# Moving two more modulation parts from TensorE into two feed-forward passes

## The chip, the cores and the metric

The kernel runs on one core of a Trainium2 chip. It is one launch. The metric is the device time of that launch in microseconds (us), the median of three runs. Engines are named as in the profile: PE is TensorE, DVE is VectorE, ACT is ScalarE, POOL is GpSimd and SP is SyncE, which issues most of the DMAs.

## The reference

Two blocks run one after the other on 256 tokens of width 1024, all in float32. The first block (depth 2) is, per layer, a SwiGLU feed-forward pass, a mixing, and a second SwiGLU pass. The second block (depth 2) works on the result `x` and on a context of 256 further tokens. It shifts and scales its activations by a modulation, and that modulation is all that this change is about:

```python
silu_c = jax.nn.silu(c)
silu_cc = jax.nn.silu(c_ctx)
for l in range(DEPTH):
    sh1, sc1, g1, sh2, sc2, g2 = jnp.split((silu_c @ w_mod[l] + b_mod[l])[:, None, :], 6, axis=-1)
    csh1, csc1, cg1, csh2, csc2, cg2 = jnp.split(silu_cc @ w_mod[l] + b_mod[l], 6, axis=-1)
    ...
    if not last:
        ...   # only here the context's g1, sh2, sc2, g2 are used
```

`w_mod` is 2 x 1024 x 6144. Per layer it gives six parts (shift, scale, gate, twice) of 1024 columns. Layer 0 needs each part for `x` and for the context. Layer 1 needs parts 0 and 1 for both, and parts 2 to 5 for `x` alone. The modulation depends on `c` and `c_ctx` only, so it can be worked out at any time before the second block.

The mixing of the first block holds a state-space branch (16 heads, worked as 8 pairs), a top-64 selection over index logits, an attention of 8 heads, and projections in and out.

## The kernel before

**Passes.** Block 1 has four feed-forward passes, called pass 1 to pass 4 here; in the code they are numbered 0 to 3. Pass 1 and 2 belong to layer 0, with mixing 1 between them; pass 3 and 4 to layer 1, with mixing 2 between them. A pass has 22 "in" pieces and 12 "out" pieces of weights. A piece is 1024 x 256 (1 MB) and comes by one DMA of SP into one of six ring slots. The order of every engine is written out by hand: each engine walks through its own list, in order, and waits on semaphores.

**One piece of a pass.** To keep float32 precision each weight piece is split into an upper part (a copy by ACT, `split_up`, L1329) and a lower part (weight minus upper, by DVE, `split_low`, L2769), three pieces ahead of PE. PE then makes 16 products with the upper part (L2084) and 16 with the lower part (L2088) into a pair of PSUM banks; two pairs are used in turn. DVE sums the two halves of each bank (L2893), which frees the pair. Each two pieces (a gate piece and an up piece) give one chunk of the hidden activation: POOL scales the gate (L1073), ACT takes its Silu (L1378), POOL scales it again (L1075), DVE multiplies gate and up (L2911), and later ACT and DVE split that chunk into upper and lower halves (L1357, L2793).

**Modulation in the mixing.** 16 modulation pieces per layer go through the ring, unsplit. For each, PE runs 8 matmuls with a 32-column stationary side that hold the Silu of `c` and `c_ctx` (L2380), and ACT copies the result out (L1431). After each four pieces a "turn" follows: eight 128 x 128 transposes on PE (L2389) and a DVE reduction into `mod` (L3179). `MOD_AT` says into which slots of the mixing each piece is put, `QKV_AT` does so for the 12 query, key and value items, `mix_fills` adds the turns. Slots are ("logit", 0 to 7), then ("head", 0 to 15) and then ("unit", 0 to 7). A head pair takes two head slots: PE broadcasts a row (L2463), DVE builds the pair's decay exponents (L3296), ACT takes the exponential (L1636), DVE scales it (L3281), PE multiplies (L2477), and DVE evicts and gates the result (L3306, L3241). In the same pair DVE runs one round of the top-64 selection. `QKV_SPLIT_AT` and `UP_SPLIT_AT` say at which slots DVE and ACT split the query, key and value pieces (L839, L1244). PE's `form1_a` for a pair of items waits until both of the pair's pieces are split.

**Modulation in passes.** Four parts of layer 1 (2 to 5, for `x` alone) are not computed by PE. They are summed by DVE in pass 2 and 3: `SUMMED_GROUPS` names pass, phase and part. Per part SP loads eight tiles of 128 x 1024 (0.5 MB each) into two buffers; DVE multiplies each by its column of the Silu and adds it to `mod_sum` (L2868 the first, L2871 the other seven), after "in" pieces 2, 4, ..., 16 or after the first eight "out" pieces. Then PE turns the sum with eight transposes into two PSUM banks (L2096, after "in" piece 18 or "out" piece 9) and DVE reduces these (L2877, two instructions, at "in" piece 20 or "out" piece 10).

**Units.** After the heads come the 8 attention units. ACT's `y_up` (L1625) copies half of the state-space result; `y_up(1)` stands in ACT's list behind the exponential of unit 0.

**Start of a mixing.** PE's first item needs the normalised activation column by column (`h_ready`); the last two columns come from DVE (L2728) after the last residual additions of the pass (L2946).

Of the kernel before, what the change touches and what calls it, by code (L numbers as in the profile page):

```python
# [16 lines left out]
ALU = mybir.AluOpType  # L17
# [56 lines left out]
MOD_PIECES = 16  # L74
MOD_TURNS = MOD_PIECES // 4
# [23 lines left out]
SUMMED_GROUPS = [(1, "in", 2), (1, "out", 3), (2, "in", 4), (2, "out", 5)]  # L99
# [3 lines left out]
assert DEPTH * MOD_TURNS + len(SUMMED_GROUPS) == DEPTH * MOD_GROUPS  # L103


def mod_group(l, n):
    return divmod(l * MOD_TURNS + n, MOD_GROUPS)


def mix_fills():  # L110
# [3 lines left out]
    for slot in slots:  # L114
        fills = out.setdefault(slot, [])
        if slot in QKV_AT:
            fills.append(("qkv", QKV_AT.index(slot)))
        for n in range(MOD_PIECES):
            if MOD_AT[n] == slot:
                fills.append(("mod", n))  # L120
                if n >= 4 and n % 4 == 1:
                    fills.append(("turn", n // 4 - 1))
        if slot == LAST_TURN_AT:
            fills.append(("turn", MOD_TURNS - 1))
# [304 lines left out]
def program(nc, g, out):  # L429

    with ExitStack() as ctx:
# [205 lines left out]
        mod_sum = mod_rows[1]  # L637
# [280 lines left out]
        def _(sp):  # L918
# [4 lines left out]
            def source(name, i, l):  # L923
# [53 lines left out]
            for j, (n, phase, group) in enumerate(SUMMED_GROUPS):  # L977
                for k, p in enumerate(SUMMED_AT[phase]):
                    summed_after[deferred[n].pos + p + NW - 1] = (KD * j + k, group, k)

            def summed_dma(n, group, k):
# [5 lines left out]
                src = rows(g["w_mod_2"], DEPTH - 1)[:, k, 4 * PC * group:4 * PC * (group + 1)]  # L987
# [218 lines left out]
        def _(act):  # L1206
# [288 lines left out]
            for l in range(DEPTH):  # L1495
# [84 lines left out]
                def take_fills(kind, i):  # L1580
                    qkv_up(kind, i)
                    for what, n in FILLS.get((kind, i), ()):
# [4 lines left out]
                        elif what == "mod":  # L1587
                            take_item(it, [(mod_rows[n // 4 % 2][:, PC * (n % 4):PC * (n % 4 + 1)],
# [67 lines left out]
                for i in range(ATT_H + 3):  # L1656
# [7 lines left out]
                    if i == 0:  # L1664
# [298 lines left out]
        def _(pe):  # L1963
# [126 lines left out]
            def summed_turn(n, p):  # L2090

                for j, (at, phase, _) in enumerate(SUMMED_GROUPS):
                    if at == n and SUMMED_TURN[phase] == p:
                        pe.wait_ge(summed_used, KD * (j + 1))
                        for c in range(8):
                            mm = pe.transpose(M[2 + c // 4][:, 128 * (c % 4):128 * (c % 4 + 1)],  # L2096
                                              mod_sum[:, 128 * c:128 * (c + 1)], ident[:, :])
# [215 lines left out]
            for l in range(DEPTH):  # L2313
# [55 lines left out]
                def fill(kind, i):  # L2369

                    for what, n in FILLS.get((kind, i), ()):
# [11 lines left out]
                        else:  # L2383
                            evicted(pe, items + FILL_ITEM["mod", 4 * n + 3])
# [3 lines left out]
                            for c in range(8):  # L2388
# [279 lines left out]
        def _(dve):  # L2668
# [188 lines left out]
            def summed_chunk(n, p):  # L2857

                for j, (at, phase, group) in enumerate(SUMMED_GROUPS):
                    if at == n and p in SUMMED_AT[phase]:  # L2860
# [3 lines left out]
                        total = mod_sum.rearrange("p (c t) -> p c t", c=4)  # L2864
                        if k == 0:
                            if j:
                                dve.wait_ge(summed_turned, j)
                            ins = dve.tensor_scalar(total, summed_w[i % 2], cc[:, k, 0:1], None, ALU.mult)  # L2868
                        else:
                            dve.wait_ge(summed_used, i)  # L2870
                            ins = dve.scalar_tensor_tensor(out=total, in0=summed_w[i % 2], scalar=cc[:, k, 0:1],  # L2871
                                                           in1=total, op0=ALU.mult, op1=ALU.add)
                        ins.then_inc(summed_used, 1)
                    if at == n and SUMMED_REDUCE[phase] == p:
                        dve.wait_ge(summed_turned, j + 1)
                        for b in range(2):
# [803 lines left out]
```

## Time and profile before

| | us |
|---|---|
| median of 3 runs (2615.91 to 2617.48) | 2617.22 |
| the profiled execution, its own time | 2615.82 |
| its span, first to last instruction | 2614.0 |
| PE busy | 2577.3 (99%) |
| PE weight loads busy | 2233.7 (85%) |
| DVE busy | 1978.4 (76%) |
| ACT busy | 1266.1 (48%) |
| POOL busy | 597.7 (23%) |

All times of rows are from the start of the span. Pass 1 runs from 13 to 202 us, mixing 1 to 453, pass 2 to 640, pass 3 to 827, mixing 2 to 1080, pass 4 to 1267; the rest is block 2. An engine that is 99% busy leaves little to gain from waits. What is left is the work it does, and the few places where it does wait. A timeline row gives start, length, engine, line, operation and, in brackets, how long the engine sat idle before it and what ended that. The next row's start is often earlier than start plus length, since instructions are pipelined; prices are read from start to start.

### The profile page before, as it was taken

What the parts mean: (1) busy time and instruction counts of PE and PEld (TensorE: products, weight loads), DVE (VectorE), ACT (ScalarE), POOL (GpSimd) and SP (SyncE); (2) the same over time, 40 slices, a digit from 0 to 9 for tenths busy, and PEclk for the clock granted to TensorE, in tenths of its full rate; (3) what the DMA queues carried; (4) which work ended last, traced back from release to release, by engine and by line L of the source; (5) the groups of instructions that cost most, each with busy time, mean ns of one, the idle gap of its engine ahead of it and who ended that gap; (6) DMA issues with size and microseconds to landing.
All of it is one profiled execution on the core that took longest, in us unless ns stands there. A gap on an engine that the chain in (4) does not pass through costs nothing.

```text
span 2614.0 us, 38588 instructions
## 1 busy us (share of the span) xinstructions
PE 2577.3 (99%) x16110; PEld 2233.7 (85%) x16110; DVE 1978.4 (76%) x2586; ACT 1266.1 (48%) x1617; POOL 597.7 (23%) x420
## 2 busy tenths in 40 slices
PE   8999999999999999999999999999999999999998
PEld 7889769888889877988898777788888899888887
DVE  8867686997997677786998645558778779865884
ACT  5545555444444545544423544444444443665543
POOL 3311010330430010232105301124313203411430
PEclk9999999999999999999999999999999999999999
DMA  8565676667766667555233222245565534445653
GB/s 259 180 194 180 202 231 203 220 220 238 242 219 215 204 203 248 166 189 194 81 97 105 75 79 65 65 161 186 177 201 187 183 114 134 121 121 155 225 178 101
DMA packets 430308, 445.47 MB, mean 170 GB/s; under 512 B 13983, under 2 KB 417560, under 8 KB 430134
## 3 DMA queue, kind: packets, MB, share of 16 engines
q1 hardware_dynamic: 426728, 436.80, 52.1%
q0 software_dynamic: 2400, 5.40, 0.9%
q8 instruction: 128, 2.10, 0.3%
q10 hardware_dynamic: 1006, 0.79, 0.1%
q14 instruction: 46, 0.38, 0.1%
HBM read 441.79 MB, written 1.17 MB: 169 GB/s over the span
## 4 chain that ended last, share of the span: by engine, by line
PE 85%; DVE 7%; issue 3%; ACT 3%; DMA 1%; POOL 1%; ACTq 0%; DVEq 0%; POOLq 0%
PE bank L2084 31%; PE bank L2044 24%; PE bank L2088 16%; PE bank L2079 3%; PE bank L2037 3%; PE bank L2619 1%; DVE over_ring L839 1%; DVE R L3418 1%; PE bank L2287 1%; PE bank L2610 1%; DMA bias_na<-rpb_scratch 1%; PE bank L2380 1%; ACT over_uppers L1244 1%; DVE lower L845 1%; DMA ring<-in_w_in 0%
## 5 line engine op out<-in xcount | busy, mean ns | idle before, releaser
L1329 ACT ACTIVATE upper<-ring 128x2048 fp32r<-128x2048 f32 (+1 forms) x237 | 441.7, 1867 | 614.8 <-PE bank L2088 608.3
L2769 DVE TENSOR_TENSOR lower<-ring,upper 128x2048 fp32r<-128x2048 f32 (+1 forms) x237 | 589.0, 2486 | 157.4 <-ACT upper L1329 157.0
L2084 PE MATMUL bank<-h_pair,upper 128*128 128x512 f32 x2464 | 603.3, 392 | 9.2 <-DVE h_pair L2823 4.6
L2084 PEld LDWEIGHTS bank<-h_pair,upper 128*128 128x128 f32 x2464 | 453.9, 189 | 100.4 <-issue 8.8
L2088 PE MATMUL bank<-h_pair,lower 128*128 128x256 f32 x2464 | 337.9, 283 | 0.0
L2044 PE MATMUL bank<-h_up,lower 128*128 128x512 f32 (+1 forms) x1280 | 337.1, 346 | 0.6 <-DVE h_low L2836 0.6
L2088 PEld LDWEIGHTS bank<-h_pair,lower 128*128 128x128 f32 x2464 | 323.5, 191 | 11.3
L2084 PE MATMUL bank<-hid_pair,upper 128*128 128x512 f32 x1232 | 297.5, 392 | 0.0
L2044 PEld LDWEIGHTS bank<-h_up,lower 128*128 128x128 f32 x1280 | 223.6, 189 | 45.9 <-issue 16.5
L2084 PEld LDWEIGHTS bank<-hid_pair,upper 128*128 128x128 f32 x1232 | 225.7, 188 | 43.2
L1075 POOL TENSOR_TENSOR A<-A 128x512 f32<-128x512 f32 x77 | 182.1, 2364 | 288.2 <-ACT A L1378 288.2
L845 DVE TENSOR_TENSOR lower<-ring,lower 128x2048 fp32r<-128x2048 f32 x70 | 163.9, 2344 | 98.5 <-ACT lower L1252 98.4
L1073 POOL TENSOR_TENSOR A<-A 128x512 f32<-128x512 f32 x77 | 155.0, 2012 | 311.7 <-DVE A L2893 180.9
L2044 PE MATMUL bank<-h_low,lower 128*128 128x512 f32 (+1 forms) x640 | 218.8, 342 | 0.0
L1252 ACT ACTIVATE lower<-ring 128x2048 fp32r<-128x2048 f32 x70 | 134.5, 1921 | 119.0 <-DMA ring<-in_w_in 88.4
L2088 PEld LDWEIGHTS bank<-hid_pair,lower 128*128 128x128 f32 x1232 | 159.8, 191 | 7.2
L2088 PE MATMUL bank<-hid_pair,lower 128*128 128x256 f32 x1232 | 162.0, 283 | 0.0
L3418 DVE SCALAR_TENSOR_TENSOR R<-R,params 128x512 f32<-128x512 f32 (+1 forms) x240 | 153.9, 706 | 0.6
L2037 PE MATMUL bank<-over_uppers,h_pair 128*128 128x512 f32 x448 | 140.5, 395 | 4.4 <-DVE over_ring L839 4.4
L1051 POOL TENSOR_TENSOR G<-G 128x512 f32<-128x512 f32 x24 | 44.9, 1871 | 394.3 <-ACT G L1342 268.3
L2044 PEld LDWEIGHTS bank<-h_low,lower 128*128 128x128 f32 x640 | 121.3, 190 | 12.7
L839 DVE TENSOR_TENSOR lower<-ring,upper 128x2048 fp32r<-128x2048 f32 (+1 forms) x38 | 84.9, 2234 | 53.6 <-ACT upper L1244 53.6
(394 smaller groups left out, 4324.1 us busy)
## 6 DMA issues: line engine op xcount, KB each, us to landing
ring<-in_w_ffn_in SPq DMA_DIRECT2D x153, 1024.0 KB, 5.1
ring<-in_w_ffn_out SPq DMA_DIRECT2D x56, 1024.0 KB, 5.1
ring<-in_w_mix_in SPq DMA_DIRECT2D x48, 1024.0 KB, 5.4
ring<-in_w_in SPq DMA_DIRECT2D x42, 1024.0 KB, 5.4
ring<-in_w_mod SPq DMA_DIRECT2D x32, 1024.0 KB, 5.4
ring<-in_w_ffn_out SPq DMA_DIRECT2D x28, 768.0 KB, 4.4
ring<-in_w_mix_out SPq DMA_DIRECT2D x16, 1024.0 KB, 8.1
xT<-in_w_mod SPq DMA_DIRECT2D x32, 512.0 KB, 6.0
```

What stands on the lines that cost most here:

```text
L839: eng.tensor_tensor(low, weight, up.bitcast(F32), ALU.subtract).then_inc(low1_ready, 1)
L845: eng.tensor_tensor(lowers[piece.slot], slots[piece.slot], uppers2[piece.up].bitcast(F32), ALU.subtract)\
L1073: pool.tensor_tensor(buf, buf, r, ALU.mult).then_inc(gate_scaled, 1)
L1075: pool.tensor_tensor(buf, buf, r, ALU.mult).then_inc(glu_scaled, 1)
L1252: act.activation(uppers2[piece.up], slots[piece.slot], ACT.Copy).then_inc(up2_ready, 1)
L1329: act.activation(f.upper(p)[:, 0:n], slot[:, 0:n], ACT.Copy).then_inc(up_ready, 1)
L2037: mm = pe.matmul(bank[:, :], x_[:, k, tokens], w_, start=k == 0 and n == 0, stop=k == KD - 1 and n == 2)
L2044: mm = pe.matmul(out, w_[:, w_cols], x_, start=first and n == 0, stop=last and n == 2)
L2084: pe.matmul(bank[:, 0:2 * T], up[:, cols], x_pair.rearrange("p e t -> p (e t)"), start=first, stop=False)
L2088: return pe.matmul(bank[:, 0:T], low[:, cols], x_pair[:, 0, :], start=False, stop=last)
L2769: dve.tensor_tensor(f.lower(p)[:, 0:n], slot[:, 0:n], f.upper(p)[:, 0:n].bitcast(F32), ALU.subtract)\
L3418: ins = dve.scalar_tensor_tensor(out=dst, in0=src, scalar=w, in1=dst, op0=ALU.mult, op1=ALU.add)
```

## The change

The diff moves two more parts out of the mixing: part 5 of layer 0, for `x` and context, into the "out" phase of pass 1, and part 1 of layer 1, for `x` and context, into the "in" phase of pass 4. For these, DVE makes two sums per loaded tile, PE turns two times eight blocks, and DVE reduces four banks. The mixings keep 12 pieces a layer instead of 16, with a turn after each three pieces (six transposes). The pieces at head slots 9, 11, 13 and 15 go; the turns now stand at logit slot 7 and units 1, 3 and 4 instead of head slots 7 and 15 and units 2 and 4. Three moves come with it: the split of query, key and value piece 7 on DVE goes from head slot 4 to 3; ACT's copy for piece 11 goes from head slot 10 to 9; `y_up(1)` goes behind unit 1 instead of unit 0. `MIXO_AFTER` is renamed to a slot that stands at the same place of the queue.

```diff
-MOD_PIECES = 16
-MOD_TURNS = MOD_PIECES // 4
+MOD_PIECES = 12
+TURNED = 3
+MOD_TURNS = MOD_PIECES // TURNED
-MOD_AT = [("logit", u) for u in (0, 1, 3, 6, 7)] + [("head", i) for i in (7, 9, 11, 13, 15)] + \
+MOD_AT = [("logit", u) for u in (0, 1, 3, 6, 7)] + [("head", 7)] + \
     [("unit", u) for u in (0, 1, 2, 2, 3, 3)]
-QKV_SPLIT_AT = [("z", 2), ("z", 3), ("logit", 3), ("logit", 5)] + [("head", i) for i in (0, 0, 2, 4, 5, 6, 9, 10)]
-UP_SPLIT_AT = QKV_SPLIT_AT[:1] + [("idxT", 0)] + QKV_SPLIT_AT[2:7] + [("head", 3)] + QKV_SPLIT_AT[8:]
-QKV_AHEAD, MIXO_AFTER = 2.5, ("mod", 9)
+QKV_SPLIT_AT = [("z", 2), ("z", 3), ("logit", 3), ("logit", 5)] + [("head", i) for i in (0, 0, 2, 3, 5, 6, 9, 10)]
+UP_SPLIT_AT = QKV_SPLIT_AT[:1] + [("idxT", 0)] + QKV_SPLIT_AT[2:11] + [("head", 9)]
+QKV_AHEAD, MIXO_AFTER = 2.5, ("qkv", 11)
-SUMMED_GROUPS = [(1, "in", 2), (1, "out", 3), (2, "in", 4), (2, "out", 5)]
+SUMMED_GROUPS = [(0, "out", 0, 5, 2), (1, "in", 1, 2, 1), (1, "out", 1, 3, 1), (2, "in", 1, 4, 1), (2, "out", 1, 5, 1),
+                 (3, "in", 1, 1, 2)]
...
-        mod_sum = mod_rows[1]
+        mod_sum = [mod_rows[1], R[:, 11264:12288]]
...
-                if n == 0:
-                    sp.wait_ge(yssq_filled, 2)
+                if f:
+                    sp.wait_ge(yssq_filled, 2 * ((f + 1) // 2))
...
-                    if i == 0:
+                    if i == 1:
                         y_up(1)
...
+                        for v in range(vectors):
+                            for c in range(8):
+                                mm = pe.transpose(M[2 - 2 * v + c // 4][:, 128 * (c % 4):128 * (c % 4 + 1)],
+                                                  mod_sum[v][:, 128 * c:128 * (c + 1)], ident[:, :])
...
-                            for c in range(8):
+                            for c in range(2 * TURNED):
                                 mm = pe.transpose(bank[c // 4][:, 128 * (c % 4):128 * (c % 4 + 1)],
...
+                        for v in range(vectors):
+                            total, c_col = mod_sum[v].rearrange("p (c t) -> p c t", c=4), cc[:, k, v:v + 1]
+                            if k == 0:
+                                ins = dve.tensor_scalar(total, summed_w[i % 2], c_col, None, ALU.mult)
+                            else:
+                                ins = dve.scalar_tensor_tensor(out=total, in0=summed_w[i % 2], scalar=c_col, in1=total,
+                                                               op0=ALU.mult, op1=ALU.add)
...
+                        for v in range(vectors):
+                            for b in range(2):
+                                dve.tensor_reduce(mod[:, layer, 8 * group + 4 * b:8 * group + 4 * b + 4, v],
+                                                  M[2 - 2 * v + b][:, :].rearrange("p (c j) -> p c j", c=4), AX.X, ALU.add)
```

## Rows read from the trace of the kernel before

**Rows 1.** The page's chain that ended last, shares of the span by engine.

```profile
PE 85%; DVE 7%; issue 3%; ACT 3%; DMA 1%; POOL 1%; ACTq 0%; DVEq 0%; POOLq 0%
```

**Rows 2.** Busy time per stage: stretch, length, then PE, PEld, DVE, ACT, POOL.

```profile
482.10:548.90 66.80, 66.80 (x386) 59.02 (x385) 66.69 (x54) 29.23 (x24) 27.58 (x13) 1.00 0.71 236
1108.50:1175.30 66.80, 66.80 (x386) 59.05 (x385) 55.83 (x49) 29.22 (x24) 25.06 (x12) 1.00 0.58 189
...
151.40:197.30 45.90, 45.90 (x266) 40.54 (x265) 24.86 (x25) 19.93 (x18) 4.01 (x2) 1.00 0.62 195
303.00:383.50 80.50, 78.05 (x447) 59.01 (x447) 67.60 (x152) 38.69 (x44) 9.08 (x12) 1.00 0.65 208
```

**Rows 3.** Timeline of PE in mixing 1, heads and the first units.

```profile
328.60 0.70 PE L2037 MATMUL bank<-over_uppers,h_pair 128*128 128x512 f32 x2 [0.86 <-DVE over_ring L839]
...
340.74 1.07 PE L2380 MATMUL bank<-ring,small 128*32 128x256 f32 x16
341.74 1.09 PE L2389 MATMUL bank<-ident,R 128*128 128x128 f32 x8
342.59 0.48 PE L2463 MATMUL bank<-csT,pick 128*128 128x512 f32 x1
...
359.99 0.70 PE L2037 MATMUL bank<-over_uppers,h_pair 128*128 128x512 f32 x2 [1.31 <-DVE over_ring L839]
...
381.46 2.00 PE L2441 MATMUL bank<-xT,ones 128*128 128x256 f32 x8 [0.29 <-ACT xT L1612]
...
390.91 1.07 PE L2380 MATMUL bank<-ring,small 128*32 128x256 f32 x16 [0.78 <-ACT R L1431]
```

**Rows 4.** Timeline of DVE in the same heads of mixing 1.

```profile
334.60 0.48 DVE L3296 TENSOR_SCALAR A<-bank,small 128x256 f32<-128x256 f32 x1 [1.19 <-PE bank L2463]
...
345.60 0.28 DVE L3179 TENSOR_REDUCE modraw<-bank 128x8 f32<-128x32 f32 x2
...
357.55 2.29 DVE L839 TENSOR_TENSOR over_ring<-ring,over_uppers 128x2048 fp32r<-128x2048 f32 x1 [1.99 <-ACT over_uppers L1244]
...
367.96 0.48 DVE L3296 TENSOR_SCALAR A<-bank,small 128x256 f32<-128x256 f32 x1 [0.57 <-PE bank L2463]
...
378.06 0.29 DVE L3179 TENSOR_REDUCE modraw<-bank 128x8 f32<-128x32 f32 x2 [0.34 <-PE bank L2389]
378.81 0.48 DVE L3306 SCALAR_TENSOR_TENSOR R<-R,small,bank 128x256 f32<-128x256 f32 x1 [0.45 <-PE bank L2477]
```

**Rows 5.** Timeline of ACT: a split's copy, and y_up before unit 1's exponential.

```profile
349.28 1.90 ACT L1244 ACTIVATE over_uppers<-ring 128x2048 fp32r<-128x2048 f32 x1
...
388.58 1.04 ACT L1625 ACTIVATE ys_pair<-R 128x1024 fp32r<-128x1024 f32 x1
```

**Rows 6.** Timeline at the start of mixing 2, all engines.

```profile
827.08 1.28 DVE L2877 TENSOR_REDUCE modraw<-bank 128x4 f32<-128x512 f32 x2
...
831.84 0.50 PE L2044 MATMUL bank<-h_pair,upper 128*128 128x256 f32 x2 [0.50 <-DVE h_pair L2728]
```

**Rows 7.** Timeline of two "in" pieces of pass 2, all engines.

```profile
506.68 3.27 POOL L1073 TENSOR_TENSOR A<-A 128x512 f32<-128x512 f32 x1 [4.03 <-DVE A L2893]
508.73 1.78 DVE L2793 TENSOR_TENSOR hid_pair<-R,hid_pair 128x512 fp32r<-128x512 f32 x1
...
509.98 1.92 ACT L1329 ACTIVATE upper<-ring 128x2048 fp32r<-128x2048 f32 x1 [3.13 <-PE bank L2088]
510.43 1.27 DVE L2871 SCALAR_TENSOR_TENSOR mod_rows<-xT,small,mod_rows 128x1024 f32<-128x1024 f32 x1
...
512.49 1.30 POOL L1075 TENSOR_TENSOR A<-A 128x512 f32<-128x512 f32 x1 [2.54 <-ACT A L1378]
512.82 3.11 DVE L2769 TENSOR_TENSOR lower<-ring,upper 128x2048 fp32r<-128x2048 f32 x1
```

**Rows 8.** Timeline of DVE and of PE in pass 1, after the table of angles.

```profile
99.86 1.29 DVE L2893 TENSOR_REDUCE R<-bank 128x256 f32<-128x512 f32 x2
...
101.21 0.96 PE L2084 MATMUL bank<-h_pair,upper 128*128 128x512 f32 x3 [0.37 <-DVE R L2893]
```

More of the change, by code:

```diff
@@ L102, with mod_chunk @@
 SUMMED_REDUCE = {"in": 20, "out": FF_IN_PIECES + 10}
-assert DEPTH * MOD_TURNS + len(SUMMED_GROUPS) == DEPTH * MOD_GROUPS
-def mod_group(l, n):
-    return divmod(l * MOD_TURNS + n, MOD_GROUPS)
+assert DEPTH * MOD_PIECES + 4 * len(SUMMED_GROUPS) == 4 * DEPTH * MOD_GROUPS
+def mod_chunk(l, n):
+    return divmod(l * 2 * MOD_PIECES + n, 40)
 def mix_fills():
@@ L120, in mix_fills @@
                 fills.append(("mod", n))
-                if n >= 4 and n % 4 == 1:
-                    fills.append(("turn", n // 4 - 1))
+                if n >= TURNED and n % TURNED == 1:
+                    fills.append(("turn", n // TURNED - 1))
         if slot == LAST_TURN_AT:
@@ L976, in _, with summed_dma @@
             summed_after = {}
-            for j, (n, phase, group) in enumerate(SUMMED_GROUPS):
+            for j, (f, phase, layer, group, _) in enumerate(SUMMED_GROUPS):
                 for k, p in enumerate(SUMMED_AT[phase]):
-                    summed_after[deferred[n].pos + p + NW - 1] = (KD * j + k, group, k)
-            def summed_dma(n, group, k):
-                if n == 0:
-                    sp.wait_ge(yssq_filled, 2)
+                    summed_after[deferred[f].pos + p + NW - 1] = (KD * j + k, f, layer, group, k)
+            def summed_dma(n, f, layer, group, k):
+                if f:
+                    sp.wait_ge(yssq_filled, 2 * ((f + 1) // 2))
                 if n >= 2:
                     sp.wait_ge(summed_used, n - 1)
-                src = rows(g["w_mod_2"], DEPTH - 1)[:, k, 4 * PC * group:4 * PC * (group + 1)]
+                src = rows(g["w_mod_2"], layer)[:, k, 4 * PC * group:4 * PC * (group + 1)]
                 sp.dma_start(summed_w[n % 2], src.rearrange("p (c t) -> p c t", c=4)).then_inc(summed_landed[n % 2], 16)
@@ L2090, in summed_turn @@
             def summed_turn(n, p):
-                for j, (at, phase, _) in enumerate(SUMMED_GROUPS):
+                for j, (at, phase, _, _, vectors) in enumerate(SUMMED_GROUPS):
                     if at == n and SUMMED_TURN[phase] == p:
                         pe.wait_ge(summed_used, KD * (j + 1))
-                        for c in range(8):
-                            mm = pe.transpose(M[2 + c // 4][:, 128 * (c % 4):128 * (c % 4 + 1)],
-                                              mod_sum[:, 128 * c:128 * (c + 1)], ident[:, :])
+                        for v in range(vectors):
+                            for c in range(8):
+                                mm = pe.transpose(M[2 - 2 * v + c // 4][:, 128 * (c % 4):128 * (c % 4 + 1)],
+                                                  mod_sum[v][:, 128 * c:128 * (c + 1)], ident[:, :])
                         mm.then_inc(summed_turned, 1)
@@ L2857, in summed_chunk @@
             def summed_chunk(n, p):
-                for j, (at, phase, group) in enumerate(SUMMED_GROUPS):
+                for j, (at, phase, layer, group, vectors) in enumerate(SUMMED_GROUPS):
                     if at == n and p in SUMMED_AT[phase]:
```

33 lines of the change are left out of this document (12 added, 21 removed).

## The prediction

> **What bounds the kernel now.** I read the page's chain first: 85% of it is PE, 7% DVE [rows 1]. So a change pays where it takes work or waits from PE, and costs where it puts any on it. Next, the busy times by stage, since the change trades a stretch of the mixing for stretches of two passes [rows 2]. In both "in" phases shown PE is busy for 66.80 of 66.80 us. With sums (pass 2) DVE is busy for 66.69 of them, without (pass 4) for 55.83. In the "out" phase of pass 1, where no sum stands yet, DVE has 24.86 of 45.90. In the heads of mixing 1 PE is busy for 78.05 of 80.50, DVE for 67.60. Clock (1.00) and DMA share (0.58 to 0.73) set no limit there. Last come the timelines. In the heads PE's waits are few and have names: 0.86 and 1.31 us on DVE's split, 0.29 and 0.78 on ACT [rows 3]. DVE waits there for ACT's copies and for PE [rows 4]. That both wait, in turn, says that the heads hang on a chain over three engines, and that a microsecond taken from PE need not be one taken from the end.
>
> **Mixing: what goes from PE.** A modulation piece takes 1.00 us of PE, 340.74 to 341.74, and a turn of eight transposes 0.85, to 342.59 [rows 3], so 0.106 a transpose. Per mixing four pieces (4.0 us) and eight of 32 transposes (0.85) go: 4.85 us.
>
> **Mixing: what the end of the heads follows.** I follow DVE, since after the removal PE comes to piece 10's item some 2 us earlier than its split. (a) Piece 7's split moves ahead of the decay of its pair, so the wait of 0.86 at 328.60 goes [rows 3]; the turn now at logit slot 7 costs 6 x 0.106 = 0.64 ahead of the heads. Net 0.22 earlier; the decay at 334.60 waited for PE and comes earlier by as much [rows 4]. The move delays its own pair's exponents by one split, but a selection round stands between them and their use, so it costs nothing; without that cover it costs up to 2.29, the length of a split. (b) The reduction at 345.60 (0.20 from start to start) moves out of this chain [rows 4]. (c) The split at 357.55 waits 1.99 for ACT's copy of piece 11 [rows 4]; at head slot 9 that copy runs right behind the one at 349.28 [rows 5], done before DVE comes. So the split ends at 359.84 - 1.99 - 0.20 - 0.22 = 357.43, and the item at 359.99 starts near 357.6. PE, without two pieces and a turn, still waits for it: this wait does not go, it grows. (d) Behind it DVE's waits for PE (0.57, 0.34, 0.45) and the reduction at 378.06 (0.29) go [rows 4]. The sums at 381.46 hang on DVE through ACT (0.29) [rows 3]. Together 0.22 + 0.20 + 1.99 + 1.36 + 0.29 = 4.06 earlier.
>
> **Mixing: units.** `y_up(1)` (1.04) stands ahead of unit 1's exponential [rows 5] and holds back the eviction for which PE waits 0.78 at 390.91 [rows 3]. Behind it, that wait goes; late next is DVE's half of the result, not needed before unit 4. Three turns of six instead of two of eight cost 18 x 0.106 - 16 x 0.106 = 0.21. So 0.57. The projections after the units keep PE full and pass the gain on. Per mixing 4.06 + 0.57 = 4.6, and for two 9.2. Ends: 8.1 a mixing if all work and all waits go from the end (4.85 + 0.86 + 1.31 + 0.29 + 0.78); 1.0 if the moves lose a split's length and DVE's waits stay. I take 4.6, the sum along the rows.
>
> **Pass 1.** Eight more tiles are loaded, the bytes that left the ring. DVE gets eight times two sums of 1.20 (1.27 at 510.43, less the overlap) [rows 7], 19.2 at most, into 45.90 - 24.86 = 21.0 us that are free [rows 2]; hidden, since splits there run three pieces ahead. If they did not fit, up to 3 us. On PE 16 transposes are 1.70. The four reductions (0.60 each) fall on DVE just ahead of the last residual. In mixing 2, which has two there, PE waits 0.50 for the last columns [rows 6], so 1.20 - 0.50 = 0.70 is covered, and four cost 2.40 - 0.70 = 1.7 at the start of mixing 1; ends 0 and 2.4.
>
> **Pass 4.** The 16 transposes again are 1.70. For the sums I take DVE's round of two pieces in pass 2. It lasts 66.80 / 6 = 11.13 us and has no idle time [rows 2], but two waits behind POOL are in it [rows 7]: the instruction at 508.73 (1.78) takes 1.1 more than it needs, since POOL's first product, come at 506.68 during the split, goes ahead of it; the split at 512.82 (3.11) takes 0.83 more, since POOL's second goes ahead. Own work is thus 9.2, with two sums 10.4. POOL's second product is pinned to PE: ACT's copy starts with the odd item's end (509.98), Silu follows, the product comes at 512.49. The even item ended half a round (5.57) before 509.94, so this is 8.1 after it. DVE's round begins with two reductions of 0.60 ahead of 506.68, at 505.33: a lag of 0.95. A second sum starts at 510.43 + 1.20 = 511.63, 6.3 into the round. While the product comes within that sum, it runs beside the reductions behind it, and the round is 10.4 + 1.1 = 11.5. The lag grows 0.37 a round, from 1.0 at piece 4 (by the same steps from a round without sums) to 2.1 at piece 10. From 8.1 - 6.3 = 1.8 on, the product slips in ahead of the second sum: 1.2 more, 12.7 a round. PE waits when an item's reductions end later than the next item, some 5.5 us on: at 99.86 they ended so, and PE waited 0.37 [rows 8]. Reductions of odd piece 11 end at 2.1 + 7.5 - 5.57 + 1.2 + 1.2 = 6.4 behind its end: 0.95. Then each round is 12.7 against 11.13: 1.6, 1.55, and of the last 0.25, since the transposes cover the rest. Together 4.35. Ends: 0 (the 66.80 - 55.83 = 11.0 that are free over six rounds [rows 2] take most of it if the waits behind POOL vanish) and 9 (every round 12.7, less the room).
>
> Behind the row, a rule: the Trainium skill (SBUF — State Buffer, "Who interferes with whom") says that a VectorE instruction with two SBUF inputs and a GpSimd one that reads SBUF exclude each other for the whole instruction, and that the order of issue decides. POOL's 3.27 against 1.30 agrees [rows 7]. By it a second sum is one more place in each round where the order can be lost, which is the rival on pass 4 below.
>
> **The sum.** -9.2 + 1.7 + 1.7 + 1.7 + 4.35 = +0.2, on the profiled execution's 2615.82 (span 2614.0 and 1.8 around it), which lies 1.4 under the median. On the median's scale: 2617.2 + 0.2, 2617. Forecast: no change, within 0.2% or 5.2 us, about what can be told from none.
>
> **Rivals.**
> 1. Faster: PE alone sets the mixings. For it: PE is busy for 97% of the heads [rows 2]. Against: DVE's waits for ACT there. Then each mixing gives 8.1, pass 4 costs only the growth past the room (1.2): -16.2 + 5.1 + 1.2 = -9.9, 2607.
> 2. Slower: the three-engine round of the heads (split, decay, exponential, scale) sets the mixings, and the removed pieces were fill. One place, head slots 3 to 10: if the moved split makes its pair's exponential late, the copy behind it is late too and DVE's 1.99 stays. It decides once that exponential comes later than the selection round ends. Then 1.0 a mixing: +0.2 + 7.2 = +7.4, 2625. For it: DVE's 67.60 of 80.50 with little slack [rows 2].
> 3. Pass 4 at its full price: every round loses to POOL once more, 9 instead of 4.35: +4.9, 2622, still within the bound. For it: 1.1 and 0.83 in a round with one sum [rows 7]. Against: the pinned product lies beside the reductions at first.
>
> **How the numbers follow.** Forecast 0.44, rival 3 0.10 (both no change: 0.54), rival 1 0.27, rival 2 0.19. The range, 2607 to 2624, reaches rival 1 and most of the way to rival 2; outside lie the outer ends of the mixing's and pass 4's terms.
>
> **What would show it.** Mixing shorter by 4 to 5 us each, with a wait near 2 us on the item after head slot 11, and none at the item of head slot 5 or at unit 2. PE waits in pass 4's "in" phase from piece 12 on, DVE without idle from piece 2 to 18. Mixing 1 starting with a wait of 1 to 2 us on DVE's last columns. Wrong: mixings shorter by 8 (rival 1) or by 1 (rival 2), or a pass 4 without waits.

## The result and the profile after

The changed kernel takes 2620.95 us (median of 16 runs, 2619.16 to 2623.43), the one before 2616.68 on the same chip. The ratio is 1.0018, with a 95% interval of 1.0011 to 1.0024: slower by some 4.3 us, where no change was forecast. (One of the 16 runs of the kernel before took 4250.57 us, unlike all others; the medians do not hang on it.) The profiled execution took 2622.4 (span 2620.6), before 2615.82.

Where the time went, from PE's first product of a stage to its first of the next, in the two profiled executions (each mixing cut at the heads' first broadcast and at the second `y_sums`):

| stretch | before | after | difference | forecast |
|---|---|---|---|---|
| pass 1, "out" | 61.44 | 63.18 | +1.74 | +1.70 |
| mixing 1, to the heads | 101.13 | 104.02 | +2.89 | +2.34 |
| mixing 1, heads | 78.60 | 75.31 | -3.29 | -4.70 |
| mixing 1, units and on | 71.73 | 72.10 | +0.37 | -0.57 |
| mixing 2, to the heads | 102.24 | 102.84 | +0.60 | +0.64 |
| mixing 2, heads | 78.60 | 75.40 | -3.20 | -4.70 |
| mixing 2, units and on | 71.75 | 72.15 | +0.40 | -0.57 |
| pass 4, "in" | 123.39 | 129.02 | +5.63 | +6.05 |
| together | | | +5.14 | +0.19 |

(The forecast's 4.06 for the heads counts the turn that moved ahead of them against the wait that goes, 0.86 - 0.64 = 0.22. In this table the turn stands in the row above, so the heads alone were to be 4.70 shorter. The rest of the spans' 6.6 us lies in stages that the change doesn't touch: 1.4 of it in the first feed-forward pass of block 2, where the clock fell in this execution and not in that of before.) The passes came out as forecast, the mixings did not. The first views of the changed kernel:

Its windows for the stretches of [rows 2], same columns (PE, PEld, DVE, ACT, POOL, granted clock, DMA share, GB/s): pass 4's first phase, pass 1's second, the heads of mixing 1.

```profile
1109.50:1182.30 72.80, 69.92 (x395) 61.08 (x394) 72.80 (x62) 31.31 (x26) 31.39 (x12) 1.00 0.70 230
151.40:197.30 45.90, 45.90 (x271) 40.70 (x270) 43.38 (x41) 20.30 (x18) 2.63 (x2) 1.00 0.82 272
305.00:385.50 80.50, 77.25 (x385) 58.98 (x383) 68.96 (x150) 39.58 (x43) 9.11 (x12) 0.98 0.56 176
```

DVE has no idle time left in pass 4, and PE waits for it; in pass 1's second phase the sums raise DVE from 24.86 to 43.38 us and PE still loses nothing but the transposes. The new sight is in the last line: the clock column was 1.00 and is 0.98.

PE in the heads and units of mixing 1, answering [rows 3]:

```profile
333.24 0.74 PE L2039 MATMUL bank<-over_uppers,h_pair 128*128 128x512 f32 x2
...
360.05 0.49 PE L2466 MATMUL bank<-csT,pick 128*128 128x512 f32 x1
362.63 1.19 PE L2039 MATMUL bank<-over_uppers,h_pair 128*128 128x512 f32 x2 [2.09 <-DVE over_ring L841]
...
369.78 0.87 PE L2480 MATMUL bank<-A,R 128*64 128x256 f32 x8
...
383.72 1.99 PE L2444 MATMUL bank<-xT,ones 128*128 128x256 f32 x8 [0.29 <-ACT xT L1614]
...
391.08 0.85 PE L2392 MATMUL bank<-ident,mod_rows 128*128 128x128 f32 x6 [0.55 <-ACT R L1433]
...
392.51 1.93 PE L2383 MATMUL bank<-ring,small 128*32 128x256 f32 x32
...
397.70 1.07 PE L2383 MATMUL bank<-ring,small 128*32 128x256 f32 x16 [0.31 <-ACT mod_rows L1433]
```

The wait of 0.86 at head slot 5's item is gone, the one at piece 10's item has grown from 1.31 to 2.09, and unit 2 has none: all three as forecast. But look at piece 10's item itself. It runs from 362.63 to 369.78, 7.15 us. Before, it ran from 359.99 [rows 3] to the product that follows it, 5.64 us:

```profile
365.63 0.87 PE L2477 MATMUL bank<-A,R 128*64 128x256 f32 x8
```

Its first two matmuls are noted with 1.19 us where [rows 3] have 0.70. The windows say why. Before, and then after, the first 2.4 us of the item:

```profile
360.00:362.40 2.40, 2.40 (x11) 1.99 (x12) 2.33 (x10) 0.00 (x0) 0.00 (x0) 1.00 1.10 359
```

```profile
362.60:365.00 2.40, 2.37 (x6) 1.92 (x7) 2.33 (x10) 0.00 (x0) 0.00 (x0) 0.50 1.10 362
365.00:369.70 4.70, 4.70 (x20) 3.61 (x18) 4.63 (x17) 1.79 (x2) 0.00 (x0) 0.91 0.40 125
```

The granted clock is 0.50 there, 1.2 instead of 2.4 GHz, and in the same time six records of matmuls stand instead of eleven. It fell at the end of PE's wait (at 362.42). In mixing 2 the same happens behind the same wait, from 987.06 us on, shortly after PE had gone on; there the item takes 7.25:

```profile
986.71 0.89 PE L2039 MATMUL bank<-over_uppers,h_pair 128*128 128x512 f32 x2 [2.09 <-DVE over_ring L841]
...
993.96 0.87 PE L2480 MATMUL bank<-A,R 128*64 128x256 f32 x8
```

```profile
984.00:994.00 10.00, 7.91 (x31) 5.80 (x27) 9.86 (x29) 2.88 (x4) 0.00 (x0) 0.83 0.66 210
```

A window over the whole heads shows only 0.98, and the page's clock line in slices of 65 us shows nothing at all.

The start of mixing 1, answering [rows 6]: DVE's four reductions ahead of the last residual, then PE.

```profile
204.44 2.48 DVE L2883 TENSOR_REDUCE modraw<-bank 128x4 f32<-128x512 f32 x4
...
207.62 1.66 DVE L2952 SCALAR_TENSOR_TENSOR xT<-bank,xT 128x256 f32<-128x256 f32 x4
```

```profile
210.40 0.50 PE L2046 MATMUL bank<-h_pair,upper 128*128 128x256 f32 x2 [1.34 <-DVE h_pair L2731]
```

Pass 4's first phase: PE's three waits, then DVE's work of one round.

```profile
1154.15 3.96 PE L2086 MATMUL bank<-h_pair,upper 128*128 128x512 f32 x16 [0.65 <-DVE R L2899]
...
1166.68 3.93 PE L2086 MATMUL bank<-h_pair,upper 128*128 128x512 f32 x16 [1.10 <-DVE R L2899]
...
1179.22 3.96 PE L2086 MATMUL bank<-h_pair,upper 128*128 128x512 f32 x16 [1.13 <-DVE R L2899]
...
1190.56 1.09 PE L2099 MATMUL bank<-ident,mod_rows 128*128 128x128 f32 x8
1191.49 1.04 PE L2099 MATMUL bank<-ident,R 128*128 128x128 f32 x8
```

```profile
1154.02 2.28 DVE L2772 TENSOR_TENSOR lower<-ring,upper 128x2048 fp32r<-128x2048 f32 x1
...
1160.21 1.78 DVE L2796 TENSOR_TENSOR hid_pair<-R,hid_pair 128x512 fp32r<-128x512 f32 x1
1161.92 1.27 DVE L2876 SCALAR_TENSOR_TENSOR mod_rows<-xT,small,mod_rows 128x1024 f32<-128x1024 f32 x1
1163.12 2.31 DVE L2876 SCALAR_TENSOR_TENSOR R<-xT,small,R 128x1024 f32<-128x1024 f32 x1
...
1166.55 2.28 DVE L2772 TENSOR_TENSOR lower<-ring,upper 128x2048 fp32r<-128x2048 f32 x1
```

```profile
1162.58 1.77 POOL L1077 TENSOR_TENSOR A<-A 128x512 f32<-128x512 f32 x1 [1.12 <-ACT A L1380]
```

The first sum takes 1.27, the second 2.31, for POOL's second product has gone ahead of it at 1162.58; the round, from split to split, is 1166.55 - 1154.02 = 12.5 us where 12.7 was forecast. The rule that the prediction cited (the Trainium skill, SBUF — State Buffer, "Who interferes with whom") agrees with these rows.

### The profile page after: what moved, and what is told of

Read it like the earlier page. It is cut to its first block, busy times and chain, and to the rows that moved or that the text cites. A ratio compares the mean times of both kernels' runs of the same rounds, so it can differ in the third digit from the quotient of the medians.

```text
span 2620.6 us, 38452 instructions
## 1 busy us (share of the span) xinstructions
PE 2578.5 (98%) x15998; PEld 2235.7 (85%) x15998; DVE 2025.5 (77%) x2626; ACT 1263.7 (48%) x1609; POOL 607.5 (23%) x420
## 4 chain that ended last, share of the span: by engine, by line
PE 84%; DVE 7%; issue 4%; ACT 2%; POOL 1%; DMA 1%; SPq 0%; ACTq 0%; POOLq 0%; DVEq 0%
PE bank L2086 28%; PE bank L2046 25%; PE bank L2090 15%; PE bank L2039 5%; PE bank L2081 3%; PE bank L2622 1%; PE bank L2613 1%; PE bank L2290 1%; DVE lower L2772 1%; DVE R L3424 1%; PE bank L2383 1%; DVE mod_rows L2876 1%; DVE R L2876 1%; DVE over_ring L841 1%; DVE lower L847 0%
## 5 line engine op out<-in xcount | busy, mean ns | idle before, releaser
L2772 DVE TENSOR_TENSOR lower<-ring,upper 128x2048 fp32r<-128x2048 f32 (+1 forms) x237 | 580.3, 2449 | 133.7 <-ACT upper L1331 133.4
L1075 POOL TENSOR_TENSOR A<-A 128x512 f32<-128x512 f32 x77 | 176.1, 2286 | 338.8 <-DVE A L2899 206.8
L1077 POOL TENSOR_TENSOR A<-A 128x512 f32<-128x512 f32 x77 | 172.3, 2238 | 256.7 <-ACT A L1380 256.7
L2046 PEld LDWEIGHTS bank<-h_low,lower 128*128 128x128 f32 x640 | 121.3, 190 | 12.7
L2046 PE MATMUL bank<-h_pair,upper 128*128 128x256 f32 x672 | 122.6, 285 | 3.2 <-DVE h_pair L2731 1.8
```

Of the source, the lines that this page charges most:

```text
L1075: pool.tensor_tensor(buf, buf, r, ALU.mult).then_inc(gate_scaled, 1)
L1077: pool.tensor_tensor(buf, buf, r, ALU.mult).then_inc(glu_scaled, 1)
L2046: mm = pe.matmul(out, w_[:, w_cols], x_, start=first and n == 0, stop=last and n == 2)
L2772: dve.tensor_tensor(f.lower(p)[:, 0:n], slot[:, 0:n], f.upper(p)[:, 0:n].bitcast(F32), ALU.subtract)\
```

## The experiments

The theory formed on these rows: PE's wait of 2.09 us (the expectations write 2.06), in which neither matmuls nor weight loads run, lets its clock fall, and each fall costs some 1.6 us. The rivals: the falls come by chance, and the loss is pass 4's round alone; or the units lost it. Each ratio is to the kernel before on the same chip, whose medians there were 2616.5 to 2617.1.

**Filling the wait.** PE makes ten throwaway transposes while it waits for piece 10's split.

```diff
-            def form1_a(it, first, s):
+            def form1_a(it, first, s, busy=0):
                 bank = start_item(it)[0]
+                for _ in range(busy):
+                    pe.transpose(bank[:, 0:128], ident[:, :], ident[:, :])
...
-                            form1_a(it, poss + FILL_PIECE[what, n // 2 * 2], n % 2)
+                            form1_a(it, poss + FILL_PIECE[what, n // 2 * 2], n % 2, 10 if n == 10 else 0)
```

> The changed kernel with one thing added: PE makes ten throwaway 128 x 128 transposes (ten times 0.106 = 1.06 us) into the bank of piece 10's item before it waits for that piece's split, once per mixing. Nothing else moves, and PE gets more work, not less. Theory A (the 2.06 us in which PE stands still there makes its clock fall from 2.4 to 1.2 GHz, and the item behind it takes 7.15 to 7.25 us instead of 5.64): the wait is cut to about 1.0 us, the granted clock stays at 1.00 behind it, the item takes 5.6 to 5.7 us again, and the kernel is shorter by 1.5 to 1.6 us a mixing, 3.1 in all: about 2617.8 on the scale on which the changed kernel takes 2620.9 and the one before 2616.7. Rival B (the fall of the clock lands there by chance, as at 13.9 us of the run before, or the item is slow for its split operands): no change, 2620.9, or up to 2 us more if the transposes come late.

Measured: 2617.61, ratio to before 1.0006 (0.9997 to 1.0014); 3.3 below the changed kernel. PE and a window of each mixing, behind the wait:

```profile
360.70 1.25 PE L2032 MATMUL bank<-ident 128*128 128x128 f32 x10
362.86 0.73 PE L2041 MATMUL bank<-over_uppers,h_pair 128*128 128x512 f32 x2 [0.91 <-DVE over_ring L841]
```

```profile
362.80:365.00 2.20, 2.14 (x9) 1.80 (x10) 2.13 (x10) 0.00 (x0) 0.00 (x0) 1.00 1.09 367
987.20:989.40 2.20, 2.20 (x12) 1.79 (x11) 2.20 (x8) 0.04 (x1) 0.00 (x0) 1.00 1.09 345
```

More work on PE, no other edit, and the clock stays at 1.00; the item takes 5.66 and 5.70 again. The heads take 73.73 and 73.80 us instead of 75.31 and 75.40. So the falls cost 1.6 us a mixing, 3.2 together, and against before the heads are 4.8 shorter, close to the forecast's 4.70. This is not the profiled execution alone: the mean granted clock over all runs is 0.9983 here, 0.9968 in the 16 runs of the changed kernel and 0.9977 in the kernel before on this chip.

**Making the wait in the kernel before.** One modulation piece goes from head slot 11 to 13.

```diff
-MOD_AT = [("logit", u) for u in (0, 1, 3, 6, 7)] + [("head", i) for i in (7, 9, 11, 13, 15)] + \
+MOD_AT = [("logit", u) for u in (0, 1, 3, 6, 7)] + [("head", i) for i in (7, 9, 13, 13, 15)] + \
```

> The kernel before with one modulation piece moved from head slot 11 to head slot 13, both mixings. No work is added or removed; PE comes 1.0 us earlier to piece 10's item, so its wait of 1.28 to 1.31 us there grows to about 2.3. Theory A: the clock falls to 1.2 GHz behind this wait in both mixings, the item takes 7.1 to 7.3 us instead of 5.64, and the heads end 1.5 us later, with the 1.0 us of the moved piece partly behind waits: 2618 to 2621 against 2616.7. Rival B: the clock stays at 1.00 there, the item takes 5.64, and the time is the same to +2.0 (the moved piece at its full price in both mixings).

Measured: 2620.75, ratio 1.0019 (1.0010 to 1.0027). PE at piece 10's item in both mixings, and the windows behind:

```profile
360.63 0.70 PE L2037 MATMUL bank<-over_uppers,h_pair 128*128 128x512 f32 x2 [2.32 <-DVE over_ring L839]
...
987.69 1.07 PE L2037 MATMUL bank<-over_uppers,h_pair 128*128 128x512 f32 x2 [1.78 <-DVE over_ring L839]
```

```profile
360.70:363.10 2.40, 2.40 (x11) 2.00 (x12) 2.33 (x9) 0.00 (x0) 0.00 (x0) 1.00 1.10 360
987.80:990.20 2.40, 2.40 (x6) 1.91 (x7) 2.33 (x9) 0.00 (x0) 0.00 (x0) 0.50 1.09 366
```

Moving one microsecond of filler made the kernel before as slow as the changed one: mixing 1 is 0.6 longer (the moved piece), mixing 2 2.4 (the piece and the fall). The two mixings of this one execution also show the price: without a fall the item takes 5.61, with it 7.24. But the theory was too sharp: the clock fell behind the shorter wait and not behind the longer. A wait of this kind makes a fall likely, not certain. Over all the profiled executions, the 14 waits of 1.78 to 2.32 us at this item (in the changed kernel and six others) were followed by ten falls; the twelve of 0.91 to 1.33 us (in the kernel before and five others) by none.

**The second sum of pass 4 elsewhere.** The two-vector part is summed in pass 2's second phase.

```diff
-SUMMED_GROUPS = [(0, "out", 0, 5, 2), (1, "in", 1, 2, 1), (1, "out", 1, 3, 1), (2, "in", 1, 4, 1), (2, "out", 1, 5, 1),
-                 (3, "in", 1, 1, 2)]
+SUMMED_GROUPS = [(0, "out", 0, 5, 2), (1, "in", 1, 2, 1), (1, "out", 1, 1, 2), (2, "in", 1, 4, 1), (2, "out", 1, 5, 1),
+                 (3, "in", 1, 3, 1)]
```

> The changed kernel with the two-vector part (part 1 of layer 1) summed in pass 2's second phase and the one-vector part 3 in pass 4's first phase, instead of the other way round; all work is kept. Theory A (a second sum is free on DVE in a second phase, where POOL has 4 of 46 us and DVE 25, and costs 4.35 us of waits in a first phase): pass 4's first phase 124.0 to 124.5 instead of 129.0, pass 2's second phase 0.85 longer (transposes, 62.3 to 63.2), pass 3 starts up to 1.2 us later (two more reductions of 0.60 ahead of its first columns); net 2.9 to 4.1 us shorter, 2617 to 2618. Rival B (the same 4 us of waits come back in pass 2's second phase, since its splits and the start of pass 3 have as little room): no change, 2620.9.

Measured: 2616.37, ratio 0.9997 (0.9988 to 1.0006). The window of pass 4's first phase:

```profile
1109.00:1182.00 73.00, 73.00 (x424) 64.61 (x423) 72.18 (x59) 31.67 (x26) 31.45 (x14) 1.00 0.70 235
```

PE waits for nothing there. The phase takes 124.27 instead of 129.02, pass 2's second phase 63.02 (0.87 more), pass 3's first phase 126.27 (1.15 more): net 2.7, a little under theory A's 2.9. The second sum costs 4.75 in pass 4, of which 0.87 are transposes and 3.9 hang on PE's waits (forecast 4.35; PE stands still for 2.88 of them, and the pieces around each wait take longer too). That the median fell by 4.6 in all is more than the swap explains. In the profiled execution one of the two falls, of mixing 2, did not come, and the mean granted clock over all runs is 0.9976 instead of 0.9968, so there were fewer falls; why, no run shows.

**The turn at unit 1 ahead of its piece.**

```diff
+                if n == 7:
+                    fills.append(("turn", 1))
                 fills.append(("mod", n))
-                if n >= TURNED and n % TURNED == 1:
+                if n >= TURNED and n % TURNED == 1 and n != 7:
```

> The changed kernel with the turn at unit 1 put ahead of the modulation piece of unit 1 instead of behind it. Theory A (of the units' 0.57 us that I forecast as a gain, 0.51 to 0.55 are lost because the turn needs the pair of banks that ACT frees only after unit 0's exponential): the turn starts without a wait, the piece behind it waits 0.0 to 0.1, the units end 0.4 to 0.5 us earlier, two mixings 0.8 to 1.0 us: about 2620. Rival B (the same eviction holds the next item in any order): nothing, the wait moves to the piece of unit 1, 2620.9.

Measured: 2621.72, ratio 1.0020 (1.0011 to 1.0030): rival B. The wait moves, and grows:

```profile
389.02 0.82 PE L2394 MATMUL bank<-ident,mod_rows 128*128 128x128 f32 x6
390.72 1.07 PE L2385 MATMUL bank<-ring,small 128*32 128x256 f32 x16 [0.89 <-ACT R L1435]
```

In either order the item two behind unit 0's piece needs that piece's bank pair, which ACT empties only after unit 0's exponential. The units take 72.5 us in both mixings, 0.3 to 0.4 more.

**Turn and reductions one piece earlier.**

```diff
-SUMMED_TURN = {"in": 18, "out": FF_IN_PIECES + 9}
-SUMMED_REDUCE = {"in": 20, "out": FF_IN_PIECES + 10}
+SUMMED_TURN = {"in": 18, "out": FF_IN_PIECES + 8}
+SUMMED_REDUCE = {"in": 20, "out": FF_IN_PIECES + 9}
```

> The changed kernel with the turn of the sums of every second phase after its ninth piece instead of the tenth, and their reductions one piece earlier too. Theory A (the four reductions at the end of pass 1, and the two at the ends of pass 2 and 3, are what PE waits for at the start of mixing 1, pass 3 and mixing 2: 2.27, up to 0.85 and 0.50 us): mixing 1 1.5 to 2.3 us shorter, pass 3's first phase 0.4 to 0.9, mixing 2 0.3 to 0.5; together 2.2 to 3.7, 2617 to 2619. Rival B (the eighth sum then ends after the ninth piece, and PE waits for it instead): 1 us or more of PE's wait ahead of the transposes in each pass, no gain, 2620 to 2622.

Measured: 2624.75, ratio 1.0035 (1.0023 to 1.0047): rival B, at more than its price. In pass 1 PE waits for the eighth sum, and its clock falls within that wait and stays low behind it:

```profile
190.98 1.97 PE L2099 MATMUL bank<-ident,mod_rows 128*128 128x128 f32 x8 [3.78 <-DVE R L2876]
```

```profile
189.20:195.90 6.70, 4.92 (x20) 4.63 (x21) 5.61 (x9) 0.00 (x0) 0.00 (x0) 0.50 0.41 141
```

Pass 1's second phase grows by 6.4 us (the wait and half the time at the lower clock), those of pass 2 and 3 by 1.6. What the edit was for did come: mixing 1 starts its heads 2.3 earlier, mixing 2 1.2, and pass 3's first phase is 0.8 shorter. So the start of mixing 1 does cost 2.3 (forecast 1.7).

**ACT's copy for piece 9 ahead of an exponential.**

```diff
-UP_SPLIT_AT = QKV_SPLIT_AT[:1] + [("idxT", 0)] + QKV_SPLIT_AT[2:11] + [("head", 9)]
+UP_SPLIT_AT = QKV_SPLIT_AT[:1] + [("idxT", 0)] + QKV_SPLIT_AT[2:9] + [("head", 5)] + QKV_SPLIT_AT[10:11] + [("head", 9)]
```

> The changed kernel with one more move: ACT's copy for the split of piece 9 at head slot 5 instead of 6, that is ahead of pair 3's exponential instead of behind it; nothing else. In the changed kernel DVE stands still 1.99 us there for this copy, as it did in two places before the change and now does in one. Theory A (DVE's chain through the heads sets the 2.06 us wait at piece 10's item, and that wait lets the clock fall): DVE's 1.99 go, PE's wait at piece 10's item falls below 0.5, no fall of the clock in the heads, each mixing 2.0 us for the wait and up to 1.6 for the clock shorter; together 5.5 to 7.2 us, 2614 to 2615.5. Rival B (PE's other work sets the heads, as rival 1 of the prediction has it, and the wait at piece 10's item only reappears at a later item): 0 to 2 us, 2619 to 2621.

Measured: 2615.72, ratio 0.9998 (0.9989 to 1.0007). The changed kernel's split of piece 9 on DVE, then that of this kernel, and PE's wait at piece 10's item in it:

```profile
343.39 2.29 DVE L841 TENSOR_TENSOR over_ring<-ring,over_uppers 128x2048 fp32r<-128x2048 f32 x1 [1.99 <-ACT over_uppers L1246]
```

```profile
341.11 2.28 DVE L841 TENSOR_TENSOR over_ring<-ring,over_uppers 128x2048 fp32r<-128x2048 f32 x1
```

```profile
361.53 0.70 PE L2039 MATMUL bank<-over_uppers,h_pair 128*128 128x512 f32 x2 [1.19 <-DVE over_ring L841]
```

DVE's 1.99 are gone, the clock did not fall, the heads take 72.88 and 72.90: 5.2 us from one copy's place, a little under theory A's 5.5. Of the 2.09 only 0.9 went at this item (a wait below 0.5 was expected), 0.9 a mixing beyond the fall. Part of the remaining 1.19 is again a copy: DVE stands still 0.57 for ACT's copy of piece 10. What else holds the split was not tried.

**Four edits together** (copy of piece 9, two-vector part in pass 2, turn ahead at unit 1, turn and reductions earlier; the diffs are those above).

> The changed kernel with four edits together: the copy of piece 9 at head slot 5, the two-vector part in pass 2's second phase, the turn at unit 1 ahead of its piece, and the sums' turns and reductions of the second phases one piece earlier. All work is kept. If the terms add: 6.4 for the copy, 3.0 for the two-vector part, 0.9 for the turn, 3.0 for the earlier reductions (one more here, at the start of pass 3): 2620.9 - 13.3 = 2607.6, which beats both kernels. Rival (they share one cover, such as DVE's time at the ends of the passes): 2610 to 2613.

Measured: 2621.14, ratio 1.0019 (1.0010 to 1.0029): both forecasts missed, since two of the four edits were the losers above. Pass 1's second phase grew by 4.0, pass 2's by 6.3 (there PE now waits for the two-vector sums as in pass 1), pass 3's by 1.6. PE's wait is 3.78 in both passes; the clock fell only behind that in pass 2.

**Two edits together** (copy of piece 9, two-vector part in pass 2; the diffs above).

> The changed kernel with two edits: ACT's copy for piece 9 at head slot 5, and the two-vector part summed in pass 2's second phase instead of pass 4's first. Theory A (the waits in the heads and the second sum of pass 4 are separate costs): 5.2 as measured for the first edit, 2.7 for the second (4.75 in pass 4, less 0.87 of transposes and 1.15 at the start of pass 3): 2620.9 - 7.9 = 2613.0, 3.9 below the kernel before. Rival B (they share something): 2615 or more.

Measured: 2613.51, ratio 0.9989 (0.9980 to 0.9998): the two terms add.

**And sums, turn and reductions all one piece earlier** (beside the two edits just above, and the diff of the turn and the reductions further up):

```diff
-SUMMED_AT = {"in": [2 * k for k in range(1, KD + 1)], "out": [FF_IN_PIECES + k for k in range(KD)]}
+SUMMED_AT = {"in": [2 * k for k in range(1, KD + 1)], "out": [FF_IN_PIECES - 1 + k for k in range(KD)]}
```

> The kernel of the run above with the sums, the turn and the reductions of every second phase each one piece earlier (sums after the last piece of the first phase and the first seven of the second, turn after the ninth piece, reductions with the next). Theory A (moving turn and reductions alone lost 3.8 us because the eighth sum was not done; with the sums moved too it is): no wait ahead of the transposes, mixing 1 2.3 shorter, pass 3's first phase 1.1 to 2.0, mixing 2 0.3 to 0.5: 3.7 to 4.8 below the run above, about 2608.7. Rival B (the sum that now stands in the last round of the first phase meets POOL and the two-piece round there, as in pass 4): pass 2's and 3's first phases 0.5 to 1.5 longer, net 0 to 2: 2611 to 2613.

Measured: 2608.42, ratio 0.9969 (0.9958 to 0.9981), 0.3 from theory A's number and faster than both kernels. From their starts to the heads mixing 1 takes 101.66 instead of 104.02 and mixing 2 101.61 instead of 102.84: 2.4 for four reductions, 1.2 for two, each at its full 0.6. In pass 1 PE turns without a wait:

```profile
186.77 1.04 PE L2099 MATMUL bank<-ident,mod_rows 128*128 128x128 f32 x8
187.65 1.04 PE L2099 MATMUL bank<-ident,R 128*128 128x128 f32 x8
```

**y_up(1) back behind unit 0.**

```diff
-                    if i == 1:
+                    if i == 0:
                         y_up(1)
```

> The changed kernel with ACT's y_up of the second half put back behind unit 0's exponential, as before the change. Theory A (the move was worth what I forecast, the 0.78 us that PE waited for ACT at unit 2 before): the units end 0.5 to 1.0 us later in each mixing, 2622 to 2623. Rival B (in the changed kernel PE waits for ACT at unit 1's turn anyway, and y_up falls beside it): 0 to 0.3 a mixing, 2621.

Measured: 2622.87, ratio 1.0022 (1.0013 to 1.0032). The wait at unit 2 is back, beside the one at the turn:

```profile
390.62 0.85 PE L2392 MATMUL bank<-ident,mod_rows 128*128 128x128 f32 x6 [0.55 <-ACT R L1433]
...
392.71 1.93 PE L2383 MATMUL bank<-ring,small 128*32 128x256 f32 x32 [0.59 <-ACT R L1433]
```

The units take 72.85 and 72.81, 0.7 more: the move itself was worth about what was forecast, 0.78 a mixing.

**The split of piece 7 back at head slot 4.**

```diff
-QKV_SPLIT_AT = [("z", 2), ("z", 3), ("logit", 3), ("logit", 5)] + [("head", i) for i in (0, 0, 2, 3, 5, 6, 9, 10)]
-UP_SPLIT_AT = QKV_SPLIT_AT[:1] + [("idxT", 0)] + QKV_SPLIT_AT[2:11] + [("head", 9)]
+QKV_SPLIT_AT = [("z", 2), ("z", 3), ("logit", 3), ("logit", 5)] + [("head", i) for i in (0, 0, 2, 4, 5, 6, 9, 10)]
+UP_SPLIT_AT = QKV_SPLIT_AT[:1] + [("idxT", 0)] + QKV_SPLIT_AT[2:7] + [("head", 3)] + QKV_SPLIT_AT[8:11] + [("head", 9)]
```

(The second pair of lines only keeps ACT's copies where they were.)

> The changed kernel with DVE's split of piece 7 put back to head slot 4, as before the change. Theory A (by my steps: the move took PE's 0.86 us at the item of head slot 5 away, of which 0.22 a mixing reach the end): the wait of 0.8 to 0.9 comes back at head slot 5, the one at piece 10's item is 0.6 to 0.9 shorter (1.2 to 1.5), and as that is what PE waited before, the clock does not fall: 1.0 to 1.6 a mixing shorter in spite of the undone move, 2618 to 2619. Rival B (DVE's whole chain moves, the wait at piece 10's item stays 2.0): the clock falls as in the changed kernel, 0 to 0.5 a mixing longer, 2621 to 2622.

Measured: 2622.46, ratio 1.0023 (1.0012 to 1.0033). PE in mixing 1:

```profile
334.09 0.70 PE L2039 MATMUL bank<-over_uppers,h_pair 128*128 128x512 f32 x2 [0.84 <-DVE over_ring L841]
...
363.41 0.71 PE L2039 MATMUL bank<-over_uppers,h_pair 128*128 128x512 f32 x2 [2.10 <-DVE over_ring L841]
```

Rival B: the wait at head slot 5 comes back, the one at piece 10's item stays, and mixing 2, where the clock falls in both kernels, is 0.5 longer. (In mixing 1 it did not fall behind this 2.10.) The interval of the ratio overlaps that of the changed kernel, so the median's 1.5 above it is not shown to be the split's.

**The repairs without the change.** The kernel before with the copies for pieces 9 and 11 at head slots 5 and 9, and sums, turn and reductions of the second phases one piece earlier (the diff of these as above).

```diff
-UP_SPLIT_AT = QKV_SPLIT_AT[:1] + [("idxT", 0)] + QKV_SPLIT_AT[2:7] + [("head", 3)] + QKV_SPLIT_AT[8:]
+UP_SPLIT_AT = QKV_SPLIT_AT[:1] + [("idxT", 0)] + QKV_SPLIT_AT[2:7] + [("head", 3), ("head", 5), ("head", 5), ("head", 9), ("head", 9)]
```

> The kernel before the change, with the repairs that made the changed kernel fast, and without the change: ACT's copies for pieces 9 and 11 at head slots 5 and 9, and the sums, turns and reductions of the second phases one piece earlier. All 16 modulation pieces stay in each mixing. Theory A (with DVE's copies early, PE's own work sets the heads, and the four pieces that the change takes out are then worth their 4 us a mixing): PE's waits of 0.86 and 1.31 go at most, 1.0 to 2.2 a mixing, and 0.8 and 0.5 at the starts of pass 3 and mixing 2: 2611 to 2613.5, 3 us or more above the repaired changed kernel's 2608.4. Rival B (the repairs are all there is, and moving the parts to DVE gives nothing by itself): 2607 to 2610.

Measured: 2612.58, ratio 0.9982 (0.9973 to 0.9991): theory A. The heads take 77.03 and 77.04 us here, with the four pieces and two turns that the change takes out of them (4.0 + 1.7 us of PE), and 72.90 in the repaired changed kernel, where PE has new waits for DVE, 1.19 at piece 10's item and 1.03 near the heads' end: 4.1 a mixing. After what the units and the passes pay for it, 4.2 us are left between the two medians. That all of this comes from moving the parts is not shown. This kernel lacks two moves that came with the change and are edits of the order alone, and PE still waits at both places:

```profile
329.23 0.70 PE L2037 MATMUL bank<-over_uppers,h_pair 128*128 128x512 f32 x2 [0.85 <-DVE over_ring L839]
...
389.98 1.07 PE L2380 MATMUL bank<-ring,small 128*32 128x256 f32 x16 [0.78 <-ACT R L1431]
```

Undone in the changed kernel, `y_up(1)` cost 0.7 a mixing and the split of piece 7 0.5 (mixing 2) to 0.9 (heads of mixing 1, 74.63 where no clock fell, against 73.73 in the kernel with the filled wait). By these, an estimate, 2.4 to 3.2 of the 4.2 us could be had without moving a part, and 1 to 2 are left for the move. The kernel before with these two moves as well was not run.

## Why the prediction was wrong

Step by step, with the sum of -9.2 + 1.7 + 1.7 + 1.7 + 4.35. The term that failed is the first: the two mixings came out 4.5 us shorter, not 9.2 (2.3 and 2.2, the four reductions at the start of mixing 1 counted apart). The other terms held within 0.6 each.

- **Mixing, heads (-4.06 each): the chain was right, the item behind it was not.** The prediction followed DVE, said that PE's wait at piece 10's item "does not go, it grows", near 2 us, and put no price on the wait itself, since DVE sets the item's start; the clock stood in it only as 1.00 [rows 2]. The start came as forecast. What failed is the silent step after it, that the item would still take its 5.64 us. It took 7.15 and 7.25, nearly half of it at the lower clock. Filling the wait gave 3.2 us back in the heads; making it in the kernel before cost 3.6 in the median, the moved piece in it. This alone is two thirds of the miss, 5.14 - 0.19 = 4.95.
- **Mixing, units (-0.57 each): came out +0.4.** The wait of 0.78 went, worth 0.7 a mixing. But "late next is DVE's half of the result" was wrong: late next was ACT's eviction of unit 0's piece, on which the turn that now stands at unit 1 waits (0.55), and another at unit 3 (0.31). Putting the turn ahead showed that any item there waits for it. These are 1.9 us of the miss.
- **Pass 1 and the start of mixing 1 (+1.70, +1.7): right in kind.** Transposes 1.74. The reductions cost 2.3, not 1.7: the 0.70 of cover that I read from PE's wait of 0.50 in mixing 2 [rows 6] is not there. Moved earlier, two reductions gave 1.2 back in mixing 2 and four gave 2.4 in mixing 1. The named wait of PE (0.50, 1.34) is only part of a late start.
- **Pass 4 (+1.70, +4.35): right.** 5.63 in all, 1.74 of them transposes; waits from piece 13 on, DVE full, rounds of 11.5 and then of 12.5.
- **The rivals, and luck.** The time lies inside the stated range and nearest to rival 3's (2622, +4.9, where +4.3 was measured). Both are luck: rival 3 wanted 9 us of waits in pass 4, and there were 3.9. Rival 2's mechanism did not happen either: DVE's 1.99 for piece 11's copy did go. Rival 1 (PE alone sets the mixings) failed on the other 1.99, for piece 9's copy, which the prediction did not look at; with it gone too, the kernel was 5.2 faster, and each mixing some 4.8 shorter than before, still not 8.1.

What stays open: why ten of fourteen such waits were followed by a fall and four were not. The four lie in one or the other mixing of kernels that mostly differ in nothing near it, so the moment of the wait seems to matter; no run varied that by itself. Block 2, which no edit touches, says that length alone does not decide: each of the 14 profiled kernels has two waits of 2.30 us there, and nine of the first and one of the second were followed by a fall. So single executions of one kernel differ by falls that have nothing to do with the edit, which is why the stages are compared here and not only the medians.

## What to carry to other kernels

A wait of PE that is "free", because another engine sets the next start, still has a price when it is long: look at the granted clock in a window of a few microseconds behind it, and add the price of a fall (here 1.6 us). When work is taken from the bounding engine, follow where its idle time will gather, and move the other engine's copy or split that ends that wait in the same change; or leave filler there. Sums for an idle engine belong in the phase where the third engine does not share its time, and they have to be done before the turn that reads them.

## What the runs showed of the hardware that was not expected

At piece 10's item the granted clock fell from 2.4 to 1.2 GHz behind ten of fourteen waits of 1.78 to 2.32 us and behind none of twelve up to 1.33, in heads that otherwise keep PE 96 to 97% busy; a fall cost 1.6 us. Ten transposes of 0.106 us at the front of the wait, which cut it to 0.91, were enough to keep the clock up in both mixings of the profiled execution. In the run with turn and reductions one piece earlier it was at 0.50 for all of the 6.7 us shown, within and behind the wait of 3.78 in pass 1; of the two such waits in the run with four edits, one was followed by a fall and one was not.
